# The 64 sample rows of the value and v products: high and low parts in one stationary tile

**Profile.** The page is one execution under the profiler, slowest core; times in us unless marked ns, Lnnn a source line. Parts: engine busy times, 40 slices in busy tenths (PEclk is TensorE's granted clock), DMA queues, the critical chain, the costliest instruction groups (busy, mean ns, idle before and its releaser), DMA issues.

```text
span 1608.8 us, 25618 instructions
## 1 busy us (share of the span) xinstructions
PE 1577.7 (98%) x8952; PEld 1400.3 (87%) x8953; DVE 1170.0 (73%) x1493; ACT 1008.5 (63%) x1193; POOL 93.1 (6%) x104
## 2 busy tenths in 40 slices
PE   8999999999999999999999999999999999999997
PEld 8899999999999979989988888888888888888785
DVE  6577437544444578733768989898998989899797
ACT  5763235444433576323467888888888788887685
POOL 3000210000000000120010000000000001000000
PEclk9999989999999999998999999999999999999999
DMA  7344444455444433443479999999999999999995
GB/s 238 124 127 140 145 138 122 130 155 146 149 144 152 131 105 119 141 143 106 132 244 367 366 374 374 367 377 367 382 372 366 373 370 379 371 369 370 374 362 200
DMA packets 223102, 398.57 MB, mean 248 GB/s; under 512 B 12368, under 2 KB 103552, under 8 KB 223024
## 3 DMA queue, kind: packets, MB, share of 16 engines
q1 hardware_dynamic: 215920, 372.84, 66.8%
q0 software_dynamic: 6752, 24.02, 4.9%
q10 hardware_dynamic: 352, 0.66, 0.1%
HBM read 383.84 MB, written 13.63 MB: 247 GB/s over the span
## 4 chain that ended last, share of the span: by engine, by line
PE 74%; DVE 8%; DMA 6%; ACT 6%; issue 5%; DVEq 0%; ACTq 0%; POOL 0%; SPq 0%; POOLq 0%
PE bank L1562 10%; PE bank L1564 10%; PE bank L1563 10%; PE bank L1907 7%; PE bank L1909 7%; PE bank L1908 7%; DMA weights_raw<-in_moe_w_up 3%; DVE weights_low L1430 3%; PE bank L1896 3%; PE bank L1898 3%; PE bank L1897 3%; DMA weights_raw<-in_moe_w_down 3%; ACT weights_high L940 2%; PE bank L1748 2%; ACT weights_high L709 1%
## 5 line engine op out<-in xcount | busy, mean ns | idle before, releaser
L1430 DVE TENSOR_TENSOR weights_low<-weights_raw,weights_high 128x1024 fp32r<-128x1024 f32 x522 | 620.0, 1220 | 78.9 <-ACT weights_high L940 69.0
L940 ACT ACTIVATE weights_high<-weights_raw 128x1024 fp32r<-128x1024 f32 x522 | 548.8, 1060 | 141.2 <-DMA weights_raw<-in_moe_w_up 54.5
L1026 DVE TENSOR_TENSOR weights_low<-weights_raw,weights_high 128x1024 fp32r<-128x1024 f32 (+1 forms) x186 | 224.4, 1212 | 286.0 <-ACT weights_high L709 285.8
L709 ACT ACTIVATE weights_high<-weights_raw 128x1024 fp32r<-128x1024 f32 (+1 forms) x186 | 193.5, 1045 | 247.7 <-PE bank L1564 239.4
L1562 PE MATMUL bank<-moving_high,weights_high 128*128 128x320 f32 x944 | 300.2, 318 | 0.7 <-DVE moving_low L1100 0.7
L1563 PE MATMUL bank<-moving_low,weights_high 128*128 128x320 f32 x944 | 296.1, 314 | 0.0
L1564 PE MATMUL bank<-moving_high,weights_low 128*128 128x320 f32 x944 | 296.0, 314 | 0.0
L1907 PE MATMUL bank<-weights_high,expert_in_high 128*128 128x512 f32 (+1 forms) x768 | 290.2, 378 | 4.1 <-DVE weights_low L1430 3.3
L1909 PE MATMUL bank<-weights_high,expert_in_low 128*128 128x512 f32 (+1 forms) x768 | 285.9, 372 | 0.0
L1908 PE MATMUL bank<-weights_low,expert_in_high 128*128 128x512 f32 (+1 forms) x768 | 285.7, 372 | 0.0
L1562 PEld LDWEIGHTS bank<-moving_high,weights_high 128*128 128x128 f32 x944 | 181.6, 192 | 4.0 <-DVE moving_low L1100 1.6
(11 more groups left out here) (327 smaller groups left out, 1833.0 us busy)
## 6 DMA issues: line engine op xcount, KB each, us to landing
weights_raw<-in_moe_w_gate SPq DMA_DIRECT2D x176, 512.0 KB, 5.5
weights_raw<-in_moe_w_up SPq DMA_DIRECT2D x176, 512.0 KB, 5.7
weights_raw<-in_moe_w_down SPq DMA_DIRECT2D x176, 512.0 KB, 5.4
weights_raw<-in_w_in SPq DMA_DIRECT2D x80, 512.0 KB, 3.6
weights_raw<-in_dense_w_gate SPq DMA_DIRECT2D x22, 512.0 KB, 3.8
weights_raw<-in_dense_w_up SPq DMA_DIRECT2D x22, 512.0 KB, 3.8
weights_raw<-in_w_out SPq DMA_DIRECT2D x16, 512.0 KB, 3.4
weights_raw<-in_dense_w_down SPq DMA_DIRECT2D x16, 512.0 KB, 3.4
```

What stands on the lines that cost most here:

```text
L940: fn(whi[:, p % RING, 0:n], raw[:, p % RING, 0:n], ACT.Copy).then_inc(high_done, 1)
L1026: v.tensor_tensor(wlo[:, p % RING, 0:n], raw[:, p % RING, 0:n], whi[:, p % RING, 0:n].bitcast(F), ALU.subtract).then_inc(low_done, 1)
L1430: v.tensor_tensor(wlo[:, p % RING, 0:n], raw[:, p % RING, 0:n], whi[:, p % RING, 0:n].bitcast(F), ALU.subtract).then_inc(low_done, 1)
```

**Starting point.**

- time, median of 3 runs: 1604.89 us (1603.32 to 1611.89)
- the profiled execution's own time: 1610.68 us
- its span in the profile: 1608.8 us
- busy: PE, DVE, ACT, POOL: 98%, 73%, 63%, 6% of the span
- mean granted clock of TensorE: 0.985 of 2.4 GHz
- v and value products, layer 0 and layer 1: from 52.6 and 563.6 us in the span

**Task.**

```
z = xn @ w_in
u, v, q, fz, iz, gz, gate_a, gate_b = jnp.split(z, cuts, axis=-1)
v = layer_norm(jax.nn.gelu(v, approximate=False), ln_v_g, ln_v_b)
a = chunk_spatial_gate(u, v, w_spatial, b_spatial)
o, s_new = hgrn2_recurrence(qf, logf, kf, iz, s0)
```

**Modification.** A tile `xs` (`sample_high_and_low`) of 128 channels by 128 columns for each of the 8 blocks holds the high parts of the 64 sample tokens in its first 64 columns and the low parts in the last 64. ACT fills it with two copies at step 2. For the sample tile, one matmul with `xs` as stationary tile takes the place of the high by high and the low by high one: rows 0 to 63 of the bank collect the first, rows 64 to 127 the second. The high by low matmul still adds to rows 0 to 63. ACT then empties the bank in two instructions, the upper half into `rows_low` (`sample_rows_low_part`), the lower half into its place, and DVE adds the two. For v the Gelu of the sample rows becomes an ACT instruction of its own behind that sum.

```diff
@@ ACT, v and value, step 5 and 7
+        def low_rows(L, sec, j, sz):
+            b, mark = tile[(L, sec, j)][0:2]
+            act.wait_ge(pe_mark, mark)
+            fn(rows_low[:], bank[b][sz:2 * sz, :], ACT.Copy)
...
                     for j, (_, sz) in enumerate(TOK):
-                        empties(L, sec, j, vn[0:sz, j, :], ACT.Gelu, sz, DA)
+                        if sz < 128:
+                            low_rows(L, sec, j, sz)
+                        empties(L, sec, j, vn[0:sz, j, :], ACT.Copy if sz < 128 else ACT.Gelu, sz, DA)
@@ ACT, between the two splits of step 6
+                if i == LN_AT:
+                    act.wait_ge(sample_summed, 2 * L + 1)
+                    fn(vn[0:64, PAIRS, :], vn[0:64, PAIRS, :], ACT.Gelu).then_inc(v_sample, 1)
@@ ACT, step 2
                 if i == GATES_AT:
-
+                    act.wait_ge(xl_ready, KD * (2 * L + 1))
+                    fn(xs[:, :, 0:64], xh[:, :, TP:T].bitcast(F), ACT.Copy)
+                    fn(xs[:, :, 64:128], xl[:, :, TP:T].bitcast(F), ACT.Copy).then_inc(xs_ready, 1)
@@ DVE, ahead of the first split of step 6 and of step 8
+            def sample_rows(out, sec, L=L):
+                dve.wait_ge(act_emptied, tile[(L, sec, NT - 1)][3])
+                v.tensor_tensor(out[0:64, PAIRS, :], out[0:64, PAIRS, :], rows_low[:], ALU.add).then_inc(sample_summed, 1)
...
+                if i == LN_AT:
+                    sample_rows(vn, "v")
+                if i == LN_AT + 2:
+                    sample_rows(V, "value")
                 split_low(c + AHEAD, 0)
@@ PE, row_products
+                        if sz < 128:
+                            pe.wait_ge(xs_ready, L + 1)
+                            if kk:
+                                mm(b[0:sz, :], xh[:, kk, t0:t0 + sz], wlo[:, p % RING, w], start=False, stop=False)
+                            ins = mm(b[:], xs[:, kk, :], whi[:, p % RING, w], start=kk == 0, stop=kk == KD - 1)
+                            if kk == 0:
+                                ins = mm(b[0:sz, :], xh[:, kk, t0:t0 + sz], wlo[:, p % RING, w], start=False, stop=False)
+                            continue
```

More of the change, by code:

```diff
@@ L192, in hybrid_trunk_program @@
     bag = place("ln_mean_var", [128, NT, 2])
+    rows_low = place("sample_rows_low_part", [64, DA], F, at[0])
     tmp = place("branch_product", [128, 2, T])
@@ L211, in hybrid_trunk_program @@
     alo = later("a_low", [128, H, T], R, region + W5)
+    xs = later("sample_high_and_low", [128, KD, 128], R, region)
     gb = later("gate_b", [128, KD, T], F, region)
@@ L326, in hybrid_trunk_program @@
     spread_psum = sem("inverse_rms_spread")
+    xs_ready = sem("sample_high_and_low_ready")
+    sample_summed = sem("sample_rows_summed")
+    v_sample = sem("v_sample_rows_ready")
     xn_ready = sem("normed_ready")
@@ L622, in _ @@
             pool.wait_ge(score_psum, score_count(L, 1))
-            pool.wait_ge(act_emptied, tile[(L, "value", NT - 1)][3])
+            pool.wait_ge(sample_summed, 2 * L + 2)
             spread_values(L, 0)
@@ L1250, in _ @@
                         dve.wait_ge(act_emptied, tile[(L, "v", j)][3])
+                        if sz < 128:
+                            dve.wait_ge(v_sample, L + 1)
                         link(v.bn_stats(bst[0:sz, j, :], vn[0:sz, j, :]))
```

**Outcome.** The edit hardly moved the run time (+0.38%).

| | before | change |
|---|---|---|
| time, median of 20 runs each | 1607.32 us (1603.32 to 1612.83) | 1614.16 us (1608.04 to 1620.76) |
| ratio, 95% interval | | 1.0038 [1.0027, 1.005] |
| the profiled execution's own time | 1610.68 us | 1620.48 us |
| mean granted clock in it | 0.985 | 0.981 |

The change makes the kernel about 6.1 us slower (4.3 to 8.0): measurable, and less than the 0.5% that the forecast called no change. The profiled execution of the change is one of its slowest, 6.3 us above the median; that of before lies 3.4 above. So the two traces can be compared stretch by stretch, but not by their ends.

A forecast was written before the change was run, and what follows sets the result against it. TensorE is 98% busy, but a chain on ACT and DVE decides its waits just behind the removed matmuls. Layer 1 +2.9, layer 0 -1.15 and one clock fall make +3.2 on 1604.9: 1608 us, range 1599 to 1615.

The forecast's parts named there:

- the second rival: Clock falls also at TensorE's 2.3 us wait in layer 0 and 3.6 in layer 1, 3.4 each: 1615 us; chance 0.19.
- the forecast's own case: The saving is eaten by the chain on ACT and DVE: 1603 to 1611 us, chance 0.58.
- The saving of 7.3 us at 0.228 per matmul: 16 of 48 sample matmuls per layer go, 3.65 us each layer, 7.3 us in both if all arrives.
- The 131 ns of the Trainium skill: Rival price per saved matmul, only 2.1 us per layer: total about 1609.5 us; chance 0.04.
- The copies, 1.1 us in both layers: ACT's two copies put off emptying q by 1.1 us, so TensorE's wait goes from 0.72 to 1.8.
- Layer 1 without the clock, +2.9: Layer 1's score copies release TensorE at 622.9 instead of 620.0, a loss of 2.9 us.
- the forecast's own last two terms, 2.2 and 0.6: Layer 1: value's last emptying on ACT 2.2 us later, then DVE's sum for value 0.6 on top.
- the wait of 4.2 us ahead of the first score group: Layer 1: TensorE, there at 587.7, waits for the decayed query until 591.9, 4.2 us in place of 1.47.
- Layer 0, -1.15: Layer 0: TensorE's start at 107.30 after the score copies comes 1.15 us earlier, behind a wait of 2.3.
- The clock, +1.5 for one fall: One clock fall behind layer 1's 4.2 us wait, costing about 1.5 us rather than 3.4.
- The prediction's own sign for that rival: New stretches of granted clock at 0.50 behind the long waits would show that the second rival holds.
- The first rival: The saving arrives, only the longer wait for q remains: 5.1 us less, 1600; chance 0.19, of it 0.05 below 1597.

The follow-up runs named there:

- kernel 1: The kernel before without the low-by-high matmul of the sample tile in v and value, nothing added; -8.0 us (-10.6 to -5.5) against before.
- kernel 2: The kernel before with only the change's two copies at step 2, which nobody reads; -1.0 us (-3.9 to 1.8) against before.
- kernel 4: The change with identity transposes into an unused bank ahead of TensorE's long waits; +4.0 us (1.1 to 6.9) against the kernel before.
- kernel 5: The change with 60 already met waits on VectorE ahead of layer 1's state updates; +9.3 us (5.6 to 12.9) against the kernel before.
- kernel 9: The change in layer 0 alone, layer 1 as in the kernel before; +1.9 us (-0.5 to 4.5), ratio 1.0012 to before.
- 12: The change with 12 already met waits on VectorE ahead of layer 1's state updates; +11.6 us (8.5 to 14.8) against the kernel before.
- 10: The change in layer 1 alone, layer 0 as in the kernel before; +9.5 us (6.1 to 13.0) against before.
- 3: The change with its two copies moved to the end of step 1; +4.8 us (2.4 to 7.4) against the kernel before.
- 8: The kernel before with 12 already met waits on VectorE ahead of layer 1's state updates; +0.8 us (-1.9 to 3.7) against before.
- 11: The change in layer 0 alone, copies at the end of step 1 and sums on GpSimd; -2.1 us (-4.3 to 0.2) against the kernel before.
- 6: The change with both sums moved from VectorE to GpSimd; +2.3 us (-0.3 to 4.8) against the kernel before.
- kernel 7: The change with copies at the end of step 1, sums on GpSimd, 18 and 12 transposes in layer 1's waits; +1.0 us, ratio 1.0006 to before.

**Where the prediction held and where it did not, point by point.**

Forecast 1608 us, +3.2 on the median then known, range 1599 to 1615; measured 1614.16, +6.1 on a median of before that 20 runs put at 1607.32. The direction and the places are right; the sum is about half of what was measured. The measured time lies inside the range only because the range reached to the second rival: it is above the 1611 of the forecast's own case and in the part, above 1613, that was given to further falls of the clock. Of the 6 us between forecast and measurement, 2.4 are the median of before, which three runs had put too low. That 1614.16 stays inside 1615 is in part luck.

- **The saving of 7.3 us at 0.228 per matmul**: kernel 1 has 3.60 of 3.65 in layer 0. The 131 ns of the Trainium skill ("TensorE: Matmul & The Clock Gate", "Back-to-back issue gap") would have given, as an estimate, 2.1 us per layer; the trace does not agree with it for this stream.
- **The copies, 1.1 us in both layers**: kernel 2 has 1.06 and 1.02.
- **Layer 1 without the clock, +2.9**: kernel 4 has +2.87 (the forecast's own last two terms, 2.2 and 0.6, add up to 2.8). The steps on the way, counted from the second emptied query in either trace: the decayed query +1.0 (forecast 1.1), the level differences +2.2 (2.3), value's last emptying +3.5 (2.2, and about 1.3 more with the fall, through TensorE), the score copies' release +4.1 (2.9, 4.4 with the fall). Of the wait of 4.2 us ahead of the first score group 0.82 stands earlier, at the bank that the first tile of value takes over from v: the step did not see that ScalarE's emptying of v comes first. The sum is 3.8.
- **Layer 0, -1.15**: -0.99 in the change, -0.97 and -0.95 in kernels 4 and 5, with a wait of 2.48 us where 2.3 was forecast (in kernels 9 and 12, with a fall of the clock behind this wait, +0.35 and +0.27).
- **The clock, +1.5 for one fall**: this is the term that was too small. The fall behind the long wait came, and in the change's profile its price was near the forecast (4.1 in all up to the second level, 2.9 + 1.5 = 4.4 forecast). But in kernels 5, 10 and 12 a fall behind the same wait cost nothing, as the chain on ScalarE hid it. And the clock fell behind the wait of 2.12 us as well and cost 1.3 more (1.3 to 1.4 in kernels 3, 10 and 12), and in kernels 9 and 12 also behind layer 0's. That is the second rival's mechanism at one of its two places, at 1.3 and not 3.4 us a fall. The prediction's own sign for that rival, new stretches at 0.50 behind these waits, is there.
- **Behind the mixer, nothing**: here the forecast had no term, and 1.7 us of the 6.1 have no place in the stretches. In the profiled executions 7.0 us lie there, from the expert counts to the end (800.2 us in place of 793.2). In other kernels the rest of the measured difference goes from -5.1 us (kernel 1) to 7.4 (kernel 5): negative in kernels 1 and 2, which have the old layer 1, 0.8 to 1.6 in kernels 8, 9 and 11, which have it too, 1.0 to 3.5 in kernels 3, 4, 6 and 7 with the new one in altered form, and 5.3 to 7.4 in kernels 5, 10 and 12 with the change's. The mean clock of the executions bears on what kind of loss it is: 0.985 to 0.986 before and 0.982 in the change make, over a span of 1610 us and with TensorE at work nearly throughout, an estimate of 5 to 6 us more lost to the lower level, about the whole difference. Where these falls sit in the executions that were timed and not profiled stays open, and so does the part of the late gather.

The first rival, that the saving arrives, falls by the waits, although the whole time of kernel 1 would suit it. Its 98% was the share in which TensorE is busy, and the place of the change is one of the few where it is not.

**What to carry to other kernels.**

A matmul saved ahead of a wait wins nothing up to that wait until the chain that ends it is shorter; here ScalarE and VectorE set the pace in layer 1, and the change gave both of them more to do. Look at each copy of a repeated stage for itself: the same edit wins in layer 0 and loses in layer 1. And once a saving turns into idle time on TensorE, count the clock into the price: in the stretches of these profiles it fell behind 14 of the 18 waits of over 2 us, and where a stretch shows what a fall cost, that was between nothing and 1.4 us.

**What the runs showed of the hardware.**

- The clock does not follow from the length of the wait alone. In the stretches it fell behind none of the waits of up to 1.76 us. It stayed up behind 2.48 us in layer 0 of the change and 2.34 us in layer 1 of kernel 5, and fell behind 2.45 us in layer 0 of kernel 9, 2.12 in layer 1 of the change and 2.07 in kernel 7. The score group behind such a fall took 0.7 to 2.2 us longer.
- An addition of 64x512 on GpSimd takes 1.28 us (0.95 was worked out from a multiplication of 64x1024); beside VectorE's scans it took 1.41, and the scans took 1.05 us longer. The Trainium skill, "SBUF — State Buffer", section "Who interferes with whom", says that a VectorE instruction with two inputs in SBUF contends with a GpSimd instruction that reads SBUF; the scan reads two, and the trace agrees.
- Loads of instructions are in the trace beside the data: the 8 KB load near the gather took 0.31 to 0.66 us. In all seven profiles where it started 0.4 to 1.0 us ahead of the last packet of the rows, that packet landed 2.3 to 2.9 us behind the expert counts; in the other seven it landed 1.1 to 1.9 us behind them. That the load delays the packet is the simplest reading, and no run isolates it.
